# Transformer block with product-key experts: the staging buffer of the routes split into two halves of 64 tokens, stored by SyncE, and the first loads of the V phase issued four tiles earlier

### What does this kernel compute?

```python
def peer_ffn(h, w_q, subkeys1, subkeys2, expert_u, expert_v):
    def block_fn(hb):                                  # 128 tokens
        qv = (hb @ w_q).reshape(PEER_BLOCK, PEER_HEADS, PEER_DKEY)
        s1 = jnp.einsum('thd,nd->thn', qv[..., :half], subkeys1)
        s2 = jnp.einsum('thd,nd->thn', qv[..., half:], subkeys2)
        ...                                            # top 16 of each, then of the sums
        wts = jax.nn.softmax(top_s.astype(jnp.float32), axis=-1)
        ug = expert_u[eidx]
        act = jax.nn.gelu(jnp.einsum('thkd,td->thk', ug, hb))
        vg = expert_v[eidx]
        return jnp.einsum('thk,thkd->td', wts * act, vg)
```

### Which lines change?

The staging buffer holds two halves of 64 tokens each. A half is filled over 8 tiles; SyncE, on the queue on which it loads the tiles, stores it in eight pieces of 0.5 MB, two behind each of the stores of activations of the 9th to the 12th tile after the half's first. The groups follow on 48 tiles without a break, and 16 plain tiles come behind them. In the V phase the routes of two tiles are loaded by one DMA; the first four tiles' activations and routes are issued behind the activations' store of tile 124.

```diff
-        stage = at("stage", [P, NKEYS, P], R[4])
+        stage = at("stage", [P, 2, NKEYS, HALF], R[4])
+        routes_in = at("routes_in", [P, RAW // 2, HALVES, 2, HALF], R[4] + 6 * KB)
...
-        routes_dram = nc.dram_tensor("routes_dram", [ND, P, NKEYS, P], F32, kind="Internal").ap()
+        routes_dram = nc.dram_tensor("routes_dram", [HALVES, P, NKEYS, HALF], F32, kind="Internal").ap()
...
+            def write_stage(half, piece):
+                keys = slice(piece * NKEYS // PIECES, (piece + 1) * NKEYS // PIECES)
+                sp.wait_ge(routes_staged, HG * (half + 1))
+                sp.dma_start(routes_dram[half, :, keys], stage[:, half % 2, keys]).then_inc(stage_written[half % 2], 16)
...
-                sp.dma_start(routes_in[:, j].rearrange("p (b t) -> p b t", b=ND),
-                             routes_dram[:, :, bass.ds(m, 1)].rearrange("b p o t -> p b (o t)")).then_inc(weighted_in[j], 16)
-            for j in range(RAW):
-                load_tile(v_view, j, j, TILES + j)
-                write_acts(TILES - RAW + j, j % 2)
-            sp.wait_ge(stage_written, 16 * PIECES * ND)
-            for j in range(RAW):
-                sp.wait_ge(acts_written[j % 2], (j // 2 + 1) * 16)
-                load_weighted(0, j, first=True)
+                if j % 2 == 0:
+                    if not first:
+                        sp.wait_ge(wt_ready, m - (RAW - 2))
+                    sp.dma_start(routes_in[:, j // 2].rearrange("p s k t -> p s (k t)"),
+                                 routes_dram[:, :, bass.ds(m, 2)].rearrange("s p k t -> p s (k t)")
+                                 ).then_inc(routes_loaded[j // 2], 16)
+            for n in range(W_TILE, TILES):
+                if n < TILES - RAW:
+                    load_tile(peer_uT, n + RAW, n % RAW, n + RAW)
+                else:
+                    load_tile(v_view, n + RAW - TILES, n % RAW, n + RAW)
+                write_acts(n, n % 2)
+                half, step = divmod(n - W_TILE - HG, HG)
+                if 0 <= half < HALVES and 1 <= step <= PIECES // 2:
+                    for piece in (2 * step - 2, 2 * step - 1):
+                        write_stage(half, piece)
+                if n == TILES - RAW:
+                    for side in range(2):
+                        sp.wait_ge(stage_written[side], 16 * PIECES * HALVES // 2)
+                    for j in range(RAW):
+                        load_weighted(0, j, first=True)
...
-            def routes_block(b, first=False):
-                with act.Fori(0, GB // RAW) as i:
-                    for j in range(RAW):
-                        tile_step(i + b * (TB // RAW) + W_TILE // RAW, j)
-                        if j == 0 and not first:
-                            act.wait_ge(stage_written, b * (16 * PIECES))
-                        stage_routes(b * GB + i * RAW + j, j % 2, i * (RAW * GT) + j * GT)
-                act.wait_ge(routes_staged, b * GB + GB)
-                with act.Fori(GB // RAW, TB // RAW) as i:
-                    ...
-                            act.dma_start(routes_dram[bass.ds(b, 1), :, keys].rearrange("o p a t -> p (o a) t"), stage[:, keys]).then_inc(stage_written, 16)
+            def two_halves(b, first=False):
+                for half in range(2):
+                    for j in range(HG):
+                        tile_step(b * (2 * HG // RAW) + (W_TILE // RAW + half * HG // RAW + j // RAW), j % RAW)
                         if j == 0 and not first:
+                            act.wait_ge(stage_written[half], b * (16 * PIECES))
+                        stage_routes(b * (2 * HG) + (half * HG + j), half, j)
...
+            with pe.Fori(1, GROUPS // 2) as i:
+                for slot in range(2):
+                    expert_tile(i * 2 + (W_TILE + slot), slot)
+                    routes_group(i * 2 + slot, slot)
+            with pe.Fori((W_TILE + GROUPS) // 2, TILES // 2) as i:
```

More of the change, by code:

```diff
@@ L124, in block_program @@
     GROUPS = TD // GT
-    GB = P // GT
-    TB = 20
+    HALF = 64
+    HALVES = TD // HALF
+    HG = HALF // GT
     PIECES = 8
@@ L196, in block_program @@
         scores = at("scores", [P, 2 * PEER_HEADS, T], R[4])
-        stage = at("stage", [P, NKEYS, P], R[4])
-        acts_in, routes_in = (at(n, [P, RAW, TD], R[4] + 6 * i * KB) for i, n in enumerate(("acts_in", "routes_in")))
+        stage = at("stage", [P, 2, NKEYS, HALF], R[4])
+        acts_in = at("acts_in", [P, RAW, TD], R[4])
+        routes_in = at("routes_in", [P, RAW // 2, HALVES, 2, HALF], R[4] + 6 * KB)
         weighted = at("weighted", [P, 2, TD], R[4] + 12 * KB)
@@ L296, in block_program @@
         hot_ready, routes_ready, routes_staged = sem("hot_ready"), sem("routes_ready"), sem("routes_staged")
-        stage_written = sem("stage_written")
+        stage_written = [sem("stage_written0"), sem("stage_written1")]
+        routes_loaded = [sem(f"routes_loaded{i}") for i in range(RAW // 2)]
         tile_high, tile_low, tile_used = sem("tile_high"), sem("tile_low"), sem("tile_used")
@@ L423, in _ @@
                 load_tile(peer_uT, raw, raw, raw, first=True)
-            with sp.Fori(0, TILES // RAW - 1) as four:
+            def write_stage(half, piece):
+                keys = slice(piece * NKEYS // PIECES, (piece + 1) * NKEYS // PIECES)
+                sp.wait_ge(routes_staged, HG * (half + 1))
+                sp.dma_start(routes_dram[half, :, keys], stage[:, half % 2, keys]).then_inc(stage_written[half % 2], 16)
+            with sp.Fori(0, W_TILE // RAW) as four:
                 for j in range(RAW):
@@ L787, in tile_step, with stage_routes @@
                 expert_gelu(four * RAW + j, j % 2, first)
-            def stage_routes(g, slot, at_token):
+            def stage_routes(g, half, j):
                 act.wait_ge(routes_ready, g + 1)
                 for q in range(2):
-                    dst = stage[:, :, bass.ds(at_token + q * GT // 2, GT // 2)]
+                    dst = stage[:, half, :, j * GT + q * GT // 2:j * GT + (q + 1) * GT // 2]
                     ins = act.activation(dst, ps[:, q].rearrange("p (t k) -> p k t", k=NKEYS), ACT.Copy)
@@ L811, in _ @@
                 tile_step(W_TILE // RAW - 1, j)
-            def routes_block(b, first=False):
-                with act.Fori(0, GB // RAW) as i:
-                    for j in range(RAW):
-                        tile_step(i + b * (TB // RAW) + W_TILE // RAW, j)
+            def two_halves(b, first=False):
+                for half in range(2):
+                    for j in range(HG):
+                        tile_step(b * (2 * HG // RAW) + (W_TILE // RAW + half * HG // RAW + j // RAW), j % RAW)
                         if j == 0 and not first:
-                            act.wait_ge(stage_written, b * (16 * PIECES))
-                        stage_routes(b * GB + i * RAW + j, j % 2, i * (RAW * GT) + j * GT)
-                act.wait_ge(routes_staged, b * GB + GB)
-                with act.Fori(GB // RAW, TB // RAW) as i:
[L823 to L827, removed]
-                            act.dma_start(routes_dram[bass.ds(b, 1), :, keys].rearrange("o p a t -> p (o a) t"), stage[:, keys]).then_inc(stage_written, 16)
[L830 to L833, removed]
+                            act.wait_ge(stage_written[half], b * (16 * PIECES))
+                        stage_routes(b * (2 * HG) + (half * HG + j), half, j)
+            two_halves(0, first=True)
+            with act.Fori(1, HALVES // 2) as b:
+                two_halves(b)
+            with act.Fori((W_TILE + HALVES * HG) // RAW, TILES // RAW) as four:
                 for j in range(RAW):
@@ L1049, in _ @@
             mm.then_inc(pairs_turned, 1)
[L1050 to L1067, removed]
+            for slot in range(2):
+                expert_tile(W_TILE + slot, slot)
+                routes_group(slot, slot, first=True)
+            with pe.Fori(1, GROUPS // 2) as i:
+                for slot in range(2):
+                    expert_tile(i * 2 + (W_TILE + slot), slot)
+                    routes_group(i * 2 + slot, slot)
+            with pe.Fori((W_TILE + GROUPS) // 2, TILES // 2) as i:
                 for slot in range(2):
@@ L1495, in hot_pair @@
                     hot_group(p * 2 + slot, slot)
[L1499 to L1524, removed]
@@ L1525, in _ @@
-            assert base + PAIRS_B - 2 == G_BODY
+            PAIRS = GROUPS // 2
+            IN_LOOP = PAIRS // 2 - 2
+            assert PAIRS % 2 == 0 and G_BODY >= EARLY + 2 * IN_LOOP + 1
+            hot_pair(1)
+            row_dots(EARLY, 0, EARLY // 2)
+            hot_pair(2)
+            with dve.Fori(1, IN_LOOP + 1) as i:
+                st.loop(i - 1, 4 + 4 * 2)
+                row_dots(i * 2 + (EARLY - 1), 1, i + (EARLY // 2 - 1))
+                hot_pair(i * 2 + 1)
+                row_dots(i * 2 + EARLY, 0, i + EARLY // 2)
+                hot_pair(i * 2 + 2)
@@ L1526, in _ @@
+            st.end(IN_LOOP)
+            row_dots(EARLY + 2 * IN_LOOP + 1, 1, EARLY // 2 + IN_LOOP)
```

(11 more changed lines are left out.)

### What does the profiler show before the change?

The page is one execution under the profiler, slowest core; times in us unless marked ns, Lnnn a source line. Parts: engine busy times, 40 slices in busy tenths (PEclk is TensorE's granted clock), DMA queues, the critical chain, the costliest instruction groups (busy, mean ns, idle before and its releaser), DMA issues.

```text
span 1917.1 us, 28311 instructions
## 1 busy us (share of the span) xinstructions
PE 1743.3 (91%) x8723; PEld 1537.1 (80%) x8723; DVE 1469.7 (77%) x2464; ACT 642.2 (33%) x879; POOL 923.5 (48%) x555
## 2 busy tenths in 40 slices
PE   1899999989979999998899699699699999999995
PEld 1787888767758899988899699699588888888884
DVE  4679999619446789999799498493388888888887
ACT  2323232342223333322344244243233333333332
POOL 2343445522223377776666567463244444444441
PEclk9799999989979999999999899899799999999997
DMA  8572322213213277776677978976899999999994
GB/s 316 221 273 77 110 88 95 81 46 111 76 44 110 88 248 244 246 252 227 216 254 253 374 253 279 338 252 265 273 343 350 357 352 353 355 351 358 356 354 150
DMA packets 312192, 449.94 MB, mean 235 GB/s; under 512 B 16936, under 2 KB 230184, under 8 KB 308045
## 3 DMA queue, kind: packets, MB, share of 16 engines
q1 hardware_dynamic: 270000, 285.79, 44.2%
q0 software_dynamic: 36864, 134.23, 20.8%
q10 hardware_dynamic: 5278, 29.30, 3.7%
HBM read 396.83 MB, written 52.43 MB: 234 GB/s over the span
## 4 chain that ended last, share of the span: by engine, by line
PE 43%; DVE 12%; DMA 5%; issue 2%; POOL 1%; ACT 0%; ACTq 0%; SPq 0%; DVEq 0%; POOLq 0%
PE ps L864 13%; PE ps L865 13%; PE ps L866 13%; PE ps L1036 4%; DMA tile_raw<-in_peer_uT 4%; DVE onehot L1419 1%; DVE gathered L1440 1%; DVE onehot L1425 1%; DVE pairs L1428 1%; DVE idx_u L1390 1%; DVE idx_u L1385 1%; DVE dots L1444 1%; DVE cand L1392 1%; DVE work L1386 1%; DVE pos_u L1408 0%
## 5 line engine op out<-in xcount | busy, mean ns | idle before, releaser
L773 ACT ACTIVATE tile_hi<-tile_raw 128x1024 fp32r<-128x1024 f32 x256 | 271.4, 1061 | 758.8 <-PE ps L866 705.8
L499 POOL TENSOR_TENSOR tile_lo<-tile_raw,tile_hi 128x1024 fp32r<-128x1024 f32 x128 | 311.4, 2434 | 226.0 <-ACT tile_hi L773 225.6
L471 POOL TENSOR_TENSOR w_lo<-w_raw,w_hi 128x2048 fp32r<-128x2048 f32 x44 | 205.6, 4673 | 394.6 <-ACT w_hi L608 394.6
L864 PE MATMUL ps<-hT_hi,tile_hi 128*128 128x384 f32 x1024 | 352.1, 344 | 33.2 <-POOL tile_lo L499 27.7
L506 POOL DMA_INDIRECT gathered<-in_peer_v,expert_v x128 | 224.1, 1751 | 290.8 <-DVE ps L1558 252.6
L866 PE MATMUL ps<-hT_hi,tile_lo 128*128 128x384 f32 x1024 | 345.6, 337 | 0.0
L865 PE MATMUL ps<-hT_lo,tile_hi 128*128 128x384 f32 x1024 | 345.5, 337 | 0.0
L864 PE MATMUL ps<-tile_hi,wt_hi 128*128 128x512 f32 x768 | 299.9, 390 | 12.4 <-DVE wt_lo L1539 12.4
L865 PE MATMUL ps<-tile_lo,wt_hi 128*128 128x512 f32 x768 | 299.6, 390 | 0.0
L866 PE MATMUL ps<-tile_hi,wt_lo 128*128 128x512 f32 x768 | 299.5, 390 | 0.0
L864 PEld LDWEIGHTS ps<-hT_hi,tile_hi 128*128 128x128 f32 x1024 | 195.1, 191 | 40.5 <-issue 22.3
(11 more groups left out here) (207 smaller groups left out, 2857.1 us busy)
## 6 DMA issues: line engine op xcount, KB each, us to landing
tile_raw<-in_peer_uT SPq DMA_DIRECT2D x128, 512.0 KB, 4.4
tile_raw<-in_peer_v SPq DMA_DIRECT2D x128, 512.0 KB, 7.1
w_raw<-in_w_in SPq DMA_DIRECT2D x28, 1024.0 KB, 5.2
acts_dram<-acts SPq DMA_DIRECT2D x128, 192.0 KB, 3.0
routes_dram<-stage ACTq DMA_DIRECT2D x24, 1024.0 KB, 11.8
acts_in<-acts_dram SPq DMA_DIRECT2D x128, 192.0 KB, 5.5
routes_in<-routes_dram SPq DMA_DIRECT2D x128, 192.0 KB, 6.7
ada_q<-in_w_ada SPq DMA_DIRECT2D x32, 512.0 KB, 7.5
```

The source lines that it names most:

```text
L471: pool.tensor_tensor(w_lo[:, u % SLOTS], w_raw[:, u % SLOTS], w_hi[:, u % SLOTS].bitcast(F32), ALU.subtract).then_inc(w_low, 1)
L499: pool.tensor_tensor(by_k(tile_lo[:, raw % 2]), tile_raw[raw], by_k(tile_hi[:, raw % 2].bitcast(F32)), ALU.subtract).then_inc(tile_low, 1)
L773: act.activation(by_k(tile_hi[:, raw % 2]), tile_raw[raw], ACT.Copy).then_inc(tile_high, 1)
L864: pe.matmul(dst, sh, mh, start=start, stop=False)
```

### What were the times without the change?

| what | before |
|---|---|
| time, median of 3 (lowest to highest) | 1918.81 us (1909.18 to 1918.86) |
| the profiled execution, its own time / its span | 1918.88 us / 1917.1 us |
| PE busy, whole span | 1743.3 us (91%) |
| DVE / POOL / ACT busy | 1469.7 us (77%) / 923.5 us (48%) / 642.2 us (33%) |
| granted TensorE clock, mean | 0.96 |
| DMA, mean over the span | 235 GB/s |
| copies into `stage`, first to last start | 963.4 to 1314.2 us |
| first load of `acts_in` and `routes_in` | 1360.1 us |

### Faster or slower?

Faster: a run takes 2.8% less time than it did.

| | before | changed |
|---|---|---|
| time, median (lowest to highest) | 1918.84 us (1909.18 to 1921.23) | 1862.81 us (1861.78 to 1867.97) |
| ratio, 95% interval | | 0.9718 (0.9691 to 0.9745) |
| span of the profiled execution | 1917.1 us | 1861.3 us |
| PE busy / idle (span less busy) | 1743.3 / 173.8 us | 1736.5 / 124.8 us |
| granted TensorE clock, mean | 0.96 | 0.973 |

Of the 55.8 us between the two spans, 49.0 us are idle time of TensorE and 6.8 us are busy time: the same 8723 matmuls, fewer of them at the lower clock.

What follows compares the result with a forecast made beforehand. TensorE was taken to pace the kernel except behind each block of groups, where store bursts fill the DMA engines, and at the turn to the V phase. 1919 - 40 - 7 + 8 = 1880 us; predicted 1879 us, range 1862 to 1898 us.

Steps and rivals of the forecast that it cites:

- the wait of TensorE shrink from 12.4 us to about 5 us: Turn to the V phase: loads finish before the last U tile, leaving short VectorE and ScalarE work; 7 us less.
- the V phase keeps its pace: V phase: it moves the same bytes and stays paced by TensorE; no change in time.
- the sum: Whole kernel: 1919 - 40 - 7 + 8 = 1880 us, from bursts spread out, shorter turn and time given back.
- The mechanism: Store bursts behind each block of groups fill the DMA engines and delay tile loads; spreading the same 25 MB saves 40 us.
- 40 us less 8 us given back: U phase from tile 64 on: 395 us becomes 355 us without bursts; two allowances of 4 us are given back.
- The step "48 x 5.95 + 16 x 4.35 = 355 us": The 64 tiles from tile 64 on, without bursts: 48 with groups and 16 plain, 355 us instead of 395 us.
- The plain tile: Tiles without a group, U phase: 4.35 us each, taken as 100 / 23.
- The 4 us allowed for the last half's stores: Last half, under plain tiles: four tiles need 24 us instead of 17, loads ahead hide some; 4 us given back.
- The 4 us allowed for the five halves stored under groups: Tiles with groups while a half is stored: loads four tiles ahead ride over most of the excess; 4 us given back.
- 420 GB/s wanted against 410 GB/s had: Tiles with groups while a half is stored: 2.5 MB in 5.95 us, just over the rate the bursts reached.
- The feared way to no gain: SyncE's queue, all six halves: stores delay loads and gathers, 48 us lost, 1920 us; within 0.5% at 0.05, slower at 0.04.

Runs made afterwards that it cites:

- the second comparison: The unaltered changed kernel timed once more beside the kernel before, both on one chip: 1867.63 us against 1913.22 us, ratio 0.9755 (0.9723 to 0.9788).

### Why the kernel is faster, and where the forecast was off

**The cause.** The kernel before sent out the routes of 128 tokens as 8 MB under four tiles without a group, three times. TensorE needs only 4.10 us for such a tile, 16.4 us for four. In the first two bursts a tile moves 1.5 MB for itself and 2 MB of stores, 14 MB in four tiles; at the 410 GB/s that the DMA engines reached, that is 34 us by estimate, and the four tiles took 35.8 and 36.9 us. In the third, with VectorE idle and no rows gathered until 1350.9 us, the last 8 plain tiles took 44.6 us against 32.8 us. The loads issued four tiles ahead were used up, and TensorE stood still in all three bursts, at a lower clock behind each stop (0.66 in the 20 us window of the first burst that began at 1080 us). In the changed kernel the same 25 MB go out as six bursts of 4 MB, five of them under tiles that also carry a group and keep TensorE busy for 5.95 us each. From the first to the last copy into the stage, 47 such tiles took 280.0 us, exactly the beat of TensorE, which was busy for all of them; so they did, within 0.1 us, in every trace with two half buffers. In the changed kernel's first trace no load of a tile took over 10.8 us there; in the kernel before, the long ones took 19.89 to 30.41 us. From the first copy to the last GELU of the U phase, TensorE's idle time fell from 41.9 to 4.2 us.

**It is the time that a burst's tiles leave for it, not the queue.** The kernel before with only its stores moved to SyncE's queue ran at a ratio of 1.0013 (0.9999 to 1.0027) to before. The changed kernel with its stores on ScalarE's queue kept the 280.0 us; only its last half, under plain tiles, was dearer by 3 to 5 us. With each half stored at twice the rate, 2 MB a tile as before but 4 MB in all, it kept 280.1 us; under plain tiles the same stores cost 11 us (76.3 us less 16 x 4.10 us). So neither the rate nor the 4 MB alone decides, but how far a burst exceeds what its tiles leave. The split gives two things at once: shorter bursts, and a second buffer, so that stores can go out under tiles with groups. No run has one without the other, and what each is worth stays open. The Trainium skill's page "DMA: Bandwidth & Descriptors", section "Queues, rings and completion order", says that each DMA engine takes turns between its queues packet by packet; by that rule, too, another queue changes who waits and not what all of them move, and the runs agree: with the blocks' stores on the queue of the loads, the longest load of a tile fell from 30.4 to 19.5 us, but ScalarE's copies waited 24.6 us for the single buffer, and TensorE for these copies 38.8 us in two waits instead of 28.2 us.

**The turn to the V phase.** The forecast had the wait of TensorE shrink from 12.4 us to about 5 us; it is 6.0 us. With the first loads of activations and routes alone put back behind the last store it was 14.8 us. The stretch behind the last GELU is 7.1 us shorter than in the kernel before and 9.4 us shorter than with these loads put back, so this part is worth 7 to 9 us. What remains, 5 us from the last GELU to TensorE's first V matmul, is a chain of short steps on ScalarE and VectorE. That the V phase keeps its pace was also right: 884 matmuls in 200 us in both kernels.

**Where the sum was off.** The forecast was 1879 us, with a range down to 1862 us; the measured 1862.81 us lies just inside, and the second comparison (ratio 0.9755, that is 1872 us on the forecast's base) lies between. The mechanism was right and the gain was put too small. That the time still lies in the range, by 0.8 us, is in part luck: 6 us of the gain come from a place that the forecast did not have (the end of this part), and the terms of the sum that were off nearly all erred towards less gain. In the traces the U phase from the first copy on fell from 395.4 to 352.6 us, by 42.8 us, where the sum had 40 us less 8 us given back. These terms make up the 11 us:
- The step "48 x 5.95 + 16 x 4.35 = 355 us" counted one interval too many: from the first copy to the last GELU there are 47 tiles with a group and 16 plain ones. That is 6 us.
- The plain tile was taken from a stretch in which VectorE still picked the experts, 4.35 us; with nothing in its way it took 4.10 us, 4 us less over 16 tiles. The 4 us allowed for the last half's stores came out larger: 72.6 us less 16 x 4.10 us is 7 us in one trace, 5 us in the other (70.5 us). The two errors nearly cancel. With that half's stores spread over eight tiles 2 us were left (67.6 us less 65.6 us), and the load of 13.86 us was gone, which shows those stores to be the cause.
- The 4 us allowed for the five halves stored under groups were not paid at all. The forecast's own figure, 420 GB/s wanted against 410 GB/s had, is an overshoot of some 2% over four tiles; TensorE was busy for all of the 280.0 us.

The feared way to no gain, stores ahead of the tile loads in one queue costing 2 us for each of 24 tiles, did not happen: the 20 of those tiles that carry groups lost nothing, and the last four cost the 5 to 7 us above.

**What stays open.** The first copy into the stage started at 963.4 us before and at 957.5 us in the changed kernel, a tenth of the gain, in a stretch ahead of anything the change moves, and the forecast had no term for it. The six traces with halves have it at 954.7 to 958.8 us, the two with blocks of 128 tokens at 963.4 and 962.8 us. The latter of these has SyncE's program laid out as in the changed kernel, which speaks against SyncE. The traces show where the time lies: from 600 us to the first copy VectorE was busy for 322.2 us before and 315.2 us in the changed kernel (321.2 us in the other trace with blocks, 314.1 to 315.7 us in all with halves), because a few of its instructions took longer; the eight that write `cand` from `vals`, of the same shape, took 17.1 us before and 11.9 us in the changed kernel. Why they did was not tried. Also, the ratio of the changed kernel was 0.9718 in one comparison and 0.9755 in the other; the gain is 2.5 to 2.8%.

### What carries over to other kernels?

Price a burst of stores by its excess: the bytes of the stretch divided by the rate that the busy DMA engines reach, less the time that the pacing engine needs. In these runs an excess of 5 us by estimate (7 MB at 410 GB/s under two tiles with groups) cost nothing, one of 8 us (10 MB under four plain tiles) cost 5 to 7 us, and one of 18 us (14 MB under four plain tiles) cost 19 and 20 us; so the loads four tiles ahead covered 5 us under tiles with groups, and at most 3 us under plain ones. If the excess is larger than they cover, split the buffer so that the bytes go out under the stretch where the pacing engine is slowest, and place the last piece with care, since it is the one that may fall where tiles are short. Moving such stores to another queue did not pay here: behind the loads, with one buffer, they renamed the wait. When counting what remains, count the intervals between the events that bound the window, and take a tile's time from a stretch without other waits.

### What did the hardware show?

- The DMA engines moved 411 GB/s over 20 us of mixed tile loads, gathers and stores, and as much as 421 GB/s in the second burst of the kernel before:

```profile
1200.00:1220.00 20.00, 9.51 (x59) 9.00 (x58) 7.64 (x11) 1.55 (x2) 4.43 (x4) 0.86 1.02 421
```

  With runs of 512 bytes among the loads, in the V phase, a share of 1.04 gave 353 GB/s, with TensorE never idle. The Trainium skill's page "DMA: Bandwidth & Descriptors", section "Measured (HBM→SBUF, 128 partitions, SWDGE, issued from GpSimd)", gives 425 GB/s for loads of 16 MB by one core whose neighbour is idle, and about 358 GB/s for each of two that stream at once. Here, with one core at work and loads and stores mixed, the trace agrees with the former: 411 and 421 GB/s.
- With TensorE starved for 13.6 of 20 us its granted clock fell to 0.66 of 2.4 GHz in that window, a mix of the two levels. The Trainium skill's page "TensorE: Matmul & The Clock Gate", Part 1, says that idle time brings the clock to 1.2 GHz; the traces agree. From the first copy to the last GELU, the mean granted clock rose from 0.95 to 1.00 as the stalls went, and the same work kept TensorE busy for 348.4 us instead of 353.5 us.
